# Second layer's modulation, norms and first projection moved into the end of the first layer

## The chip, the core and the metric

The kernel runs on one core of one Trainium2 chip. The core's engines run side by side and wait for each other by semaphores: TensorE (PE, with its weight loads as PEld), VectorE (DVE), ScalarE (ACT), GpSimd (POOL) and SyncE (SP, which here issues most of the DMAs). The metric is device time in microseconds; less is better.

## What is computed

Two layers over 512 tokens (256 context, 256 latent) of width 1024, all float32. The part of a layer's beginning and end that matters here, from the reference:

```python
mod = split(silu(c) @ w_ada + b_ada)            # shift, scale, gate of both sub-layers, for context and latent tokens
h   = rms_norm(x, g_pre) * (1 + scale) + shift  # first sub-layer's input
p   = h @ w_in                                  # one projection: attention A, z, xBC, dt, recurrence, attention D
... four mixers, w_out, residual ...
y   = routed_experts(tokens, top 8 of 64) + shared expert
x   = x + gate * rms_norm(y, g_post)            # end of the layer; the second layer starts from this x
```

In the second layer only the latent tokens are carried to the end, since the output is the latent stream alone; z is then needed for tokens 256 to 511 only, dt for all.

## The kernel before

Both layers are one Python loop over `l`; each pass writes one block of five instruction streams, one for each engine, and a barrier of all engines stands between the passes. Nothing moves over that barrier but DMAs already issued. The order on each engine is the order of the code.

**Start of a layer.** DVE normalizes the four tiles of 128 tokens (L1610, L1612: H = X times 1/rms). PE turns H so that the channels lie on partitions (`transposes`, L1076; 32 transposes of 128x128), ACT copies them to HT (L770). PE multiplies silu(c) by the first 2048 columns of w_ada in four pieces of 512 (`ada_piece`, L1086); DVE copies the rows (L1620), PE turns them (L1107), DVE makes scale and shift (MC), and then multiplies HT in place (L1641). PE then projects: piece `P_PROJ + 0` is z and dt, 264 columns for each of four tiles, or the 8 columns of dt alone for the two context tiles of the second layer (L1123); `P_PROJ + 1` and `+ 2` are the recurrence's and the SSD's channels (L1126); attention's pieces follow. ACT copies each result from its PSUM bank (L832 for z, L835 for the recurrence). The weights come over a ring of three buffers that SP fills. ACT also issues some 30 small DMAs with the layer's parameters: nine row parameters first (L787), then, from L794 to L815, the others, router_w last; the semaphore `act_par` counts these.

**End of the first layer.** The expert loop takes two units of 32 rows at a time: up (L1388), turn (L1454), down (L1413). ACT copies the results to YSB (L1023) and POOL scatters them to `yrows` in DRAM (L740). When the last scatter has landed SP reads everything back in 16 loads of 1 MB (L619; four tiles of four loads, nine buffers YK that lie over the weight ring). Of each load DVE adds one half (L2105) and PE the other, by diagonal weights (L1595, two banks in turn). After a tile's fourth load DVE adds PE's sum (L2114). ACT then squares and sums (L1051, L1053), and DVE's `finish` multiplies by gate and 1/rms and adds to X (L2078, L2081, L2083); for tiles 0 to 2 it stands behind the second load of the next tile. ACT also squares the new X for the next layer's norm (L1056, L1060, L1062). While the last loads are used SP fetches three pieces of the next layer's w_ada into the ring (L626).

Of the kernel before, what the change touches and what calls it, by code (L numbers as in the profile page):

```python
# [20 lines left out]
P = 128  # L21
# [41 lines left out]
def build(nc, I, out):  # L63
    ctx = ExitStack()
    with ctx:
# [200 lines left out]
        DG = at(rHT + 2048, NT, TOPK - KV_DVE, P)  # L266
# [10 lines left out]

        sems = []
# [141 lines left out]
        v_end = sem("v_end")  # L420
        nums = [s.num for s in sems]
# [14 lines left out]
        def slot_of(n):  # L436
            return n % 3
# [3 lines left out]
        def landed(n):  # L441
            k = slot_of(n)
            layer = 16 * sum(d for m, d in enumerate(dmas_of) if slot_of(m) == k)
            return sp_land[k], l * layer + 16 * sum(d for m, d in enumerate(dmas_of[:n + 1]) if slot_of(m) == k)
# [55 lines left out]
        for l in range(DEPTH):  # L500
          last = l == DEPTH - 1
          TS = (2, 3) if last else (0, 1, 2, 3)
          NTS = len(TS)
# [17 lines left out]
          with nc.Block() as block:  # L521

            @block.sync
            def _(sp):
# [4 lines left out]
                for n in range(N_STATIC):  # L529
                    k = slot_of(n)  # L530
                    if n >= 3:
                        sp.wait_ge(*done_of[n - 3])
# [68 lines left out]
                load_down(NE - 1, NSLOT - 1)  # L601
                for k in range(NSLOT):
# [17 lines left out]
                if not last:  # L620
                    w_next = lay("w_ada", l + 1).rearrange("(p c) n -> p c n", c=8)
                    for k in range(3):
# [3 lines left out]
                        sp.dma_start(at(ring[k], 8, 512), w_next[:, :, k * 512:(k + 1) * 512]).then_inc(sp_land[k], 16)  # L626
# [9 lines left out]
            def _(pool):  # L636
                pool.memset(RAD1, 0.0).then_inc(pool_clr, 1)
# [125 lines left out]
            def _(act):  # L763
# [17 lines left out]
                r = 0  # L781
                for name, rows, pat in (("lru_conv_w", 8, "j (k p) -> (j k) p"), ("lru_conv_b", 2, "(k p) -> k p"),
# [4 lines left out]
                    act.dma_start(PR[r:r + rows, :], lay(name, l).rearrange(pat, p=P)[0:rows]).then_inc(act_pr, 16)  # L787
                    r += rows
                out_of_transposes(0, (0, 1, 2, 3))
# [37 lines left out]
                for o in range(20):  # L827
# [135 lines left out]
                for k in range(2):  # L963
# [3 lines left out]
                    act.activation(SHS[:, K0:], bank[2 + 2 * k][:, K0:], ACT.Silu).then_inc(a_sh, 1)  # L967
                for j in range(0 if last else 2 * NTS):
# [72 lines left out]
                else:  # L1041
                    act.wait_ge(pe_sh, 4)
# [4 lines left out]
                    for i, t in enumerate(TS):  # L1047
# [6 lines left out]
                        if i:  # L1054
                            act.wait_ge(v_end, i)
                            act.activation(HT[:, 2 * (i - 1):2 * i, :] if i == 1 else H[:, i - 1, :].rearrange("p (c n) -> p c n", c=2),  # L1056
                                           X[:, i - 1, :].rearrange("p (c n) -> p c n", c=2), ACT.Square,
                                           accum_out=SSX[:, i - 1:i]).then_inc(a_ss, 1)
# [1122 lines left out]
```

## Time and profile before

| | us |
|---|---|
| median of three runs | 1929.11 (1929.11 to 1932.59) |
| the profiled execution | 1934.48, of which its span 1932.6 |
| expert loop of the first layer ends (last down matmul) | 1038.3 |
| read-back to the barrier | 1042.1 to 1097.4 |
| second layer's start up to its first channel matmul | 1097.4 to 1143.5 |

Times in the profile count from the span's start. In a row of the order in time the first number is the start, the second the length; rows of one kind that follow each other are merged ("x24"), and the bracket says how long the engine sat idle before and who ended that. A float32 matmul with 512 columns stands as two rows of PE. [...]

### The profile page before, as it was taken

Reading aid. Unit: us, or ns where it says so; the run is one execution under the profiler, and the core shown is the slowest. Engines: PE = TensorE matmul, PEld = TensorE weight load, DVE = VectorE, ACT = ScalarE, POOL = GpSimd, SP = SyncE. Lnnn points to the kernel's source line nnn. Section 1 sums busy time; section 2 is a strip of 40 time slices with the busy share of each in tenths; the row PEclk is TensorE's granted clock in tenths of the full one; section 3 lists DMA queues with packets and bytes.
Section 4 is the critical chain, followed back from the end, with each engine's and each line's share of the span. In section 5 each row is a group of like instructions: output and inputs, shape, how many; then the busy total and the mean of one; then the engine's idle time right before and its main releaser. Section 6 shows DMA issues by size and latency. Waiting matters only on the chain. (4 is left out here: it accounts for less than half of the span.)

```text
span 1932.6 us, 40105 instructions
## 1 busy us (share of the span) xinstructions
PE 1731.1 (90%) x12249; PEld 733.9 (38%) x12250; DVE 843.7 (44%) x2841; ACT 590.7 (31%) x1223; POOL 243.7 (13%) x252
## 2 busy tenths in 40 slices
PE   5999789888989999889996689979789999999996
PEld 4545554432323333323332355545423333333332
DVE  2255683454544555445553625655422323232222
ACT  2142372222323333323333204234122222222322
POOL 0002300102222222222221000230000000000000
PEclk9999799999999999999998879979899999999998
DMA  9314710557999999998964863471579999999991
GB/s 340 106 65 158 279 68 1 196 210 281 403 410 413 403 403 398 413 401 341 377 270 174 326 208 109 150 287 35 207 287 414 401 368 409 414 414 413 413 389 75
DMA packets 155291, 552.19 MB, mean 286 GB/s; under 512 B 20840, under 2 KB 25676, under 8 KB 138328
## 3 DMA queue, kind: packets, MB, share of 16 engines
q1 hardware_dynamic: 132704, 507.10, 67.1%
q0 software_dynamic: 15824, 42.18, 5.8%
q10 hardware_dynamic: 6696, 1.98, 0.5%
q8 instruction: 47, 0.77, 0.2%
q14 instruction: 20, 0.16, 0.0%
HBM read 535.59 MB, written 24.25 MB: 290 GB/s over the span
## 5 line engine op out<-in xcount | busy, mean ns | idle before, releaser
L1388 PE MATMUL bank<-arena 128*32 128x512 f32 x4064 | 501.7, 611 | 33.6 <-issue 18.2
L1413 PE MATMUL bank<-arena 128*32 128x512 f32 x2032 | 249.7, 606 | 24.5 <-issue 23.1
L1388 PEld LDWEIGHTS bank<-arena 128*32 128x32 f32 x4064 | 111.5, 111 | 243.4 <-issue 225.8
L1965 DVE COPY arena<-arena 128x12 bf16 (+1 forms) x260 | 51.4, 198 | 243.2 <-issue 242.4
L2020 DVE TENSOR_TENSOR arena<-arena,bank 64x512 f32<-64x512 f32 x127 | 86.5, 681 | 161.7 <-ACT arena L988 159.8
L1011 ACT ACTIVATE arena<-bank 128x128 f32<-128x128 f32 x127 | 35.2, 277 | 374.0 <-PE bank L1454 374.0
L1023 ACT ACTIVATE arena<-bank 128x512 f32<-128x512 f32 x127 | 75.8, 597 | 222.7 <-PE bank L1413 222.7
L1123 PE MATMUL bank<-arena 128*128 128x512 f32 (+3 forms) x384 | 133.8, 508 | 3.3 <-DVE arena L1641 3.0
L740 POOL DMA_INDIRECT yrows<-arena x80 | 81.1, 1013 | 411.6 <-ACT arena L1023 411.6
L1413 PEld LDWEIGHTS bank<-arena 128*32 128x32 f32 x2032 | 57.0, 109 | 148.2 <-issue 143.7
L1378 PEld LDWEIGHTS bank<-arena 128*128 128x128 f32 x508 | 71.3, 210 | 106.8 <-issue 101.5
L988 ACT ACTIVATE arena<-bank 64x512 f32<-64x512 f32 x127 | 75.6, 595 | 100.7 <-PE bank L1388 100.7
L1126 PE MATMUL bank<-arena 128*128 128x512 f32 (+1 forms) x256 | 100.0, 552 | 0.0
L1123 PEld LDWEIGHTS bank<-arena 128*128 128x128 f32 x384 | 78.4, 213 | 56.7 <-issue 47.1
L1378 PE MATMUL bank<-arena 128*128 128x128 f32 x508 | 95.0, 310 | 1.0 <-DMA arena<-hrows,arena 1.0
L725 POOL DMA_INDIRECT arena<-hrows,arena x81 | 82.8, 1022 | 90.4 <-DVE arena L1995 53.0
L1449 PE MATMUL bank<-arena 64*128 64x512 f32 x376 | 93.4, 615 | 0.7 <-ACT arena L1023 0.7
L1371 PE MATMUL bank<-arena 128*64 128x512 f32 x376 | 91.8, 610 | 0.0
L1295 PE MATMUL bank<-arena 128*128 128x512 f32 x192 | 82.9, 593 | 1.1 <-DVE arena L1813 1.1
L1086 PE MATMUL bank<-arena 128*2 128x192 f32 (+2 forms) x1280 | 52.9, 326 | 31.3 <-DMA arena<-in_w_ada 25.8
L1454 PEld LDWEIGHTS bank<-arena 64*128 64x128 f32 x254 | 39.4, 201 | 109.1 <-issue 109.1
L2022 DVE TENSOR_TENSOR arena<-arena 64x256 f32<-64x256 f32 x127 | 53.1, 418 | 62.2 <-ACT arena L992 62.2
(338 smaller groups left out, 2006.5 us busy)
## 6 DMA issues: line engine op xcount, KB each, us to landing
arena<-in_exp_w_gate SPq DMA_DIRECT2D x128, 1024.0 KB, 10.5
arena<-in_exp_w_up SPq DMA_DIRECT2D x128, 1024.0 KB, 13.5
arena<-in_exp_w_down SPq DMA_DIRECT2D x128, 1024.0 KB, 12.5
arena<-in_w_ada SPq DMA_DIRECT2D x10, 3072.0 KB, 12.7
arena<-in_w_ada SPq DMA_DIRECT2D x8, 2048.0 KB, 14.1
arena<-in_w_in SPq DMA_DIRECT2D x8, 2048.0 KB, 9.4
arena<-yrows SPq DMA_DIRECT2D x16, 1024.0 KB, 18.4
arena<-in_w_out SPq DMA_DIRECT2D x4, 2048.0 KB, 9.9
```

The lines of the kernel that those rows point to most:

```text
L725: pool.indirect_dma_start(out=XG[k], out_offset=None, in_=hrows, in_offset=bass.IndirectOffsetOnAxis(ap=GIX[k], axis=0), bounds_check=2 * ...
L740: pool.indirect_dma_start(out=yrows, out_offset=bass.IndirectOffsetOnAxis(ap=SIXS[u], axis=0), in_=YSB[u], in_offset=None, bounds_check=2 ...
L1023: act.activation(YSB[0 if last else u], bank[2][:, :], ACT.Copy).then_inc(a_y, 1)
L1123: ins = pe.matmul(bank[o % 4][:, c0:width], HT[:, c, tile_of(j)], w[:, c, c0:], start=(c == 0), stop=(c == 7))
L1126: ins = pe.matmul(bank[o % 4][:, c0:], w[:, c, tile_of(j)], HT[:, c, c0:], start=(c == 0), stop=(c == 7))
L1295: ins = pe.matmul(bank[2 * t + hf][:, :], MT[:, c, tile_of(t)], w[:, c, :], start=(c == 0), stop=(c == 7))
L1371: ins = pe.matmul(bank[4][SLOTS * h:SLOTS * h + SLOTS, :], OHF[:, i, :], HM[:, i, h * 512:(h + 1) * 512], start=(i == 0), stop=(i == 1))
L1378: ins = pe.transpose(bank[4][:, c * P:(c + 1) * P], XG[par][:, c:512:4], IDENT)
L1388: ins = pe.matmul(bank[0][r:r + UNIT, :], XGT[:, c, hh, un, :], wv[un][:, :, hh, c, :], start=(c == 0), stop=(c == 3))
L1413: ins = pe.matmul(bank[2][r:r + UNIT, :], HIDT[:, c, UNIT * un:UNIT * un + UNIT], wv[un][:, c, cg * 512:(cg + 1) * 512], start=(c == 0), s ...
L1449: ins = pe.matmul(bank[acc[i][cg]][:, :], OHW[r, i, :], YSB[0][r, :], start=False, stop=False)
L2020: dve.tensor_tensor(HL[0:64, :], HL[0:64, :], bank[0][0:64, :], ALU.add).then_inc(v_gu, 1)
```

## The change

1. **Modulation.** Behind the last expert's loads SP fetches four pieces of the second layer's w_ada, the first into MOD (free there) and one into each of three expert buffers as its up weights are used. PE multiplies piece 0 between the last two down blocks and pieces 1 to 3 behind the loop, then turns the rows; DVE copies them and makes MC. The nine row parameters of the second layer are issued by ACT in the first layer, after the shared expert's silu.
2. **Norms and turning.** Inside the read-back DVE normalizes tile i-1 behind the third load of tile i (`norm_next`); PE turns it (`turn_next`) at the same place; ACT makes its own square root for each tile and copies the turned tile with scale and shift in one step. For the last tile half of that is DVE's.
3. **First projection.** SP fetches z's and dt's weights ahead of the read-back. `project_next` is run by PE behind the read-back: tiles 0 and 1 (dt alone), tile 2, and, when its norm and turning are done, tile 3. ACT copies the four results.
4. The second layer then begins with `P_PROJ + 1`, whose weights, and those of the two pieces after it, are fetched in the place of w_ada's pieces. Its ring starts one buffer further. DG, the diagonal weights, lies elsewhere.

```diff
@@ SP, end of the expert loop, and read-back
                 load_down(NE - 1, NSLOT - 1)
+                if not last:
+                    for i in range(N_NEXT):
+                        if i:
+                            sp.wait_ge(pe_gu, blocks_up_to(NE - N_NEXT + i) + 1)
+                            sp.sem_inc(sp_go, 1)
+                        sp.dma_start(at(next_at[i], 8, 512), w_next[:, :, i * 512:(i + 1) * 512]).then_inc(sp_nad[i], 16)
...
                 if not last:
+                    sp.wait_ge(pe_piece, N_ADA + 1)
+                    wz = at(rMOD, 8, 264)
+                    sp.dma_start(wz[:, :, 0:256], p_next[:, :, C_Z:C_Z + 256]).then_inc(sp_nz, 16)
+                    sp.dma_start(wz[:, :, 256:264], p_next[:, :, C_DT:C_DT + 8]).then_inc(sp_nz, 16)
...
+                        if n in (0, 3):
+                            sp.wait_ge(pe_piece, N_ADA + 2 + n // 3)
...
-                        sp.dma_start(at(ring[k], 8, 512), w_next[:, :, k * 512:(k + 1) * 512]).then_inc(sp_land[k], 16)
+                        c0 = (C_LRU, C_XBC, C_A)[k]
+                        sp.dma_start(at(ring[k], 8, 512), p_next[:, :, c0:c0 + 512]).then_inc(sp_land[slot_of(P_PROJ + 1 + k)], 16)
@@ ACT, read-back of tile i
-                        act.activation(H[:, 0, :], YS[:, t, :], ACT.Square, accum_out=SS[:, t:t + 1]).then_inc(a_fs, 1)
+                        act.activation(JUNK, YS[:, t, :], ACT.Square, accum_out=SS[:, t:t + 1]).then_inc(a_fs, 1)
...
+                        act.wait_ge(v_end, i + 1)
+                        act.activation(JUNK, X[:, t, :], ACT.Square, accum_out=SSX[:, t:t + 1]).then_inc(a_ss, 1)
+                        act.wait_ge(a_ss, SS0 + 2 * i + 1)
+                        act.activation(SSTDX[:, t:t + 1], SSX[:, t:t + 1], ACT.Sqrt, bias=EPSC, scale=1.0 / DM).then_inc(a_ss, 1)
+                        for hh in range(2):
+                            if i == NTS - 1 and hh == 0:
+                                continue
+                            act.wait_ge(pe_tr, 8 + 2 * NTS + 2 * i + hh + 1)
+                            for q in range(4):
+                                c = 4 * hh + q
+                                ins = act.activation(HT[:, c, tile_of(t)], bank[6 + hh][:, q * P:(q + 1) * P], ACT.Identity,
+                                                     scale=MC[:, 8 + c, t // 2:t // 2 + 1], bias=MC[:, c, t // 2:t // 2 + 1])
+                            ins.then_inc(a_tr, 1)
+                    for j in range(NT):
+                        act.wait_ge(pe_pj, 20 + j + 1)
+                        z0 = 0 if j >= 2 else 256
+                        act.activation(Z[:, j, z0:264], bank[j][:, z0:264], ACT.Copy).then_inc(a_pj, 1)
@@ PE
+                    if not last and k == 0:
+                        next_piece(0)
...
+                    for i in range(1, N_NEXT):
+                        next_piece(i)
+                    turn_mods((v_ada, N_ADA + 4), 2)
+                    def turn_next(t):
+                        for hh in range(2):
+                            pe.wait_ge(v_h, 4 + NTS + t + 1)
+                            if t:
+                                pe.wait_ge(a_tr, 8 + 2 * NTS + 2 * t - 1 + hh)
+                            for q in range(4):
+                                ins = pe.transpose(bank[6 + hh][:, q * P:(q + 1) * P], H[:, t, (4 * hh + q) * P:(4 * hh + q + 1) * P], IDENT)
+                            ins.then_inc(pe_tr, 1)
...
                         ins.then_inc(pe_kd, 1)
+                        if i and k == 2:
+                            turn_next(i - 1)
+                    pe.wait_ge(sp_nz, 32)
+                    pe.wait_ge(v_yk, NTS - 1)
+                    project_next(0)
+                    project_next(1)
+                    pe.wait_ge(v_yk, NTS)
+                    project_next(2)
+                    turn_next(NT - 1)
+                    project_next(NT - 1)
@@ DVE
+                    def norm_next(t):
+                        dve.wait_ge(a_ss, SS0 + 2 * t + 2)
+                        link(dve.reciprocal(RSTD[:, t:t + 1], SSTDX[:, t:t + 1]))
+                        dve.tensor_scalar(H[:, t, :], X[:, t, :], RSTD[:, t:t + 1], None, ALU.mult).then_inc(v_h, 1)
...
                         if i and k == 1:
                             finish(i - 1)
+                        if i and k == 2:
+                            norm_next(i - 1)
```

Where the instructions stand then. PE in the read-back, third and fourth load of tile 1 (`sp_yk6`, `sp_yk7`) and the first of tile 2; before:

```order
L1595 MATMUL bank2<-arena 128x512 [waits sp_yk6]
L1595 MATMUL bank3<-arena 128x512
L1595 MATMUL bank2<-arena 128x512 [waits sp_yk7]
L1595 MATMUL bank3<-arena 128x512
L1595 MATMUL bank0<-arena 128x512 [waits v_yk,sp_yk8]
L1595 MATMUL bank1<-arena 128x512
```

and now, with the eight transposes of tile 0 (L1672) between them, which wait for DVE's `v_h`:

```order
L1696 MATMUL bank2<-arena 128x512 [waits sp_yk6]
L1696 MATMUL bank3<-arena 128x512
L1672 MATMUL bank6<-arena 128x128 [waits v_h]
L1672 MATMUL bank6<-arena 128x128 x3
L1672 MATMUL bank7<-arena 128x128 [waits v_h]
L1672 MATMUL bank7<-arena 128x128 x3
L1696 MATMUL bank2<-arena 128x512 [waits sp_yk7]
L1696 MATMUL bank3<-arena 128x512
```

The fourth load's matmuls now stand behind the wait for tile 0's norm.

DVE in the same stretch, from the second load of tile 1 to the sum of tile 1; before:

```order
L2105 SCALAR_TENSOR_TENSOR arena<-arena 128x1024 [waits v_kd,sp_yk5]
L2078 RECIPROCAL arena<-arena 128x1 [waits a_fs]
L2081 SCALAR_TENSOR_TENSOR arena<-arena 128x1024 [waits pool_gate2,v_q]
L2083 TENSOR_TENSOR arena<-arena 128x1024 [waits v_q]
L2105 SCALAR_TENSOR_TENSOR arena<-arena 128x1024 [waits v_kd,sp_yk6]
L2105 SCALAR_TENSOR_TENSOR arena<-arena 128x1024 [waits v_kd,sp_yk7]
L2114 TENSOR_TENSOR arena<-arena,bank2 128x512 [waits pe_kd,v_kd]
L2114 TENSOR_TENSOR arena<-arena,bank3 128x512
```

and now:

```order
L2240 SCALAR_TENSOR_TENSOR arena<-arena 128x1024 [waits v_kd,sp_yk5]
L2196 RECIPROCAL arena<-arena 128x1 [waits a_fs]
L2199 SCALAR_TENSOR_TENSOR arena<-arena 128x1024 [waits pool_gate2,v_q]
L2201 TENSOR_TENSOR arena<-arena 128x1024 [waits v_q]
L2240 SCALAR_TENSOR_TENSOR arena<-arena 128x1024 [waits v_kd,sp_yk6]
L2230 RECIPROCAL arena<-arena 128x1 [waits a_ss]
L2231 TENSOR_SCALAR arena<-arena 128x1024 [waits v_q]
L2240 SCALAR_TENSOR_TENSOR arena<-arena 128x1024 [waits v_kd,sp_yk7]
L2251 TENSOR_TENSOR arena<-arena,bank2 128x512 [waits pe_kd,v_kd]
L2251 TENSOR_TENSOR arena<-arena,bank3 128x512
```

Two instructions (the norm of tile 0, which waits for ACT's `a_ss`) have come between the third and the fourth load.

PE at the border of the layers, the second layer's z and dt projection (four tiles) and first channel matmul; before, all behind the barrier:

```order
L1123 MATMUL bank0<-arena 128x8 [waits v_hm,sp_land1]
L1123 MATMUL bank0<-arena 128x8 [waits v_hm] x7
L1123 MATMUL bank1<-arena 128x8 x8
L1123 MATMUL bank2<-arena 128x264 x8
L1123 MATMUL bank3<-arena 128x264 x8
L1126 MATMUL bank0<-arena 128x512 [waits a_pj,sp_land2]
```

and now, ahead of the barrier (L531, L1116), behind the read-back's last matmul:

```order
L1696 MATMUL bank3<-arena 128x512
L1684 MATMUL bank0<-arena 128x8 [waits a_tr,v_yk,sp_nz]
L1684 MATMUL bank0<-arena 128x8 x7
L1684 MATMUL bank1<-arena 128x8 [waits a_tr]
L1684 MATMUL bank1<-arena 128x8 x7
L1684 MATMUL bank2<-arena 128x264 [waits a_tr,v_yk]
L1684 MATMUL bank2<-arena 128x264 x7
L1672 MATMUL bank6<-arena 128x128 [waits a_tr,v_h]
L1672 MATMUL bank6<-arena 128x128 x3
L1672 MATMUL bank7<-arena 128x128 [waits a_tr,v_h]
L1672 MATMUL bank7<-arena 128x128 x3
L1684 MATMUL bank3<-arena 128x264 [waits v_hm,a_tr]
L1684 MATMUL bank3<-arena 128x264 x7
L531 UNCONDITIONAL_BRANCH
L1116 UNCONDITIONAL_BRANCH [waits barrier_Pool_Activation_PE_DVE_SP_release]
L1186 MATMUL bank0<-arena 128x512 [waits a_pj,sp_land2]
```

Tile 3's turning stands between the projections of tiles 2 and 3, and the channel matmul is the first instruction behind the barrier.

## Rows read from the trace of the kernel before

**Rows 1.** The page's DMA issues: KB each, median us from issue to landing.

```profile
arena<-in_w_ada SPq DMA_DIRECT2D x8, 2048.0 KB, 14.1
```

**Rows 2.** In order of time: layer border and start of the second layer.

```profile
1095.62 0.30 ACT L1062 ACTIVATE arena<-arena 128x4 f32<-128x4 f32 x1
1097.41 0.52 POOL L637 MEMSET arena<- 128x512 f32 x1 [56.62 <-DMA yrows<-arena]
1097.67 4.01 DVE L1612 TENSOR_SCALAR arena<-arena 128x1024 f32<-128x1024 f32 x4
1106.56 5.42 PE L1086 MATMUL bank<-arena 128*2 128x128 f32 x192
1143.46 44.86 PE L1126 MATMUL bank<-arena 128*128 128x512 f32 x128
```

**Rows 3.** In order of time: the expert loop's end and the read-back's start.

```profile
1031.12 1.92 PE L1413 MATMUL bank<-arena 128*32 128x512 f32 x16 [1.56 <-issue]
1035.66 2.65 PE L1413 MATMUL bank<-arena 128*32 128x512 f32 x16 [2.24 <-issue]
1042.14 28.11 SPq L619 DMA_DIRECT2D arena<-yrows  x16
1047.89 10.05 PE L1595 MATMUL bank<-arena 128*128 128x512 f32 x16 [9.59 <-DMA arena<-yrows]
```

**Rows 4.** In order of time: read-back, tile 1, and the ends of the others.

```profile
1062.36 1.28 DVE L2081 SCALAR_TENSOR_TENSOR arena<-arena 128x1024 f32<-128x1024 f32 x1
1063.68 1.23 DVE L2083 TENSOR_TENSOR arena<-arena 128x1024 f32<-128x1024 f32 x1
1064.82 2.67 DVE L2105 SCALAR_TENSOR_TENSOR arena<-arena 128x1024 f32<-128x1024 f32 x2
1065.84 1.98 PE L1595 MATMUL bank<-arena 128*128 128x512 f32 x4 [0.53 <-DMA arena<-yrows]
1067.93 1.29 DVE L2114 TENSOR_TENSOR arena<-arena,bank 128x512 f32<-128x512 f32 x2 [0.44 <-PE bank L1595]
1069.25 1.06 ACT L1051 ACTIVATE arena<-arena 128x1024 f32<-128x1024 f32 x1 [7.12 <-DVE arena L2114]
1070.43 0.29 ACT L1053 ACTIVATE arena<-arena 128x1 f32<-128x1 f32 x1
1088.84 1.28 DVE L2114 TENSOR_TENSOR arena<-arena,bank 128x512 f32<-128x512 f32 x2 [0.72 <-PE bank L1595]
```

**Rows 5.** In order of time: four transposes, and an ACT copy of 128x128 from PSUM.

```profile
1014.50 0.75 PE L1378 MATMUL bank<-arena 128*128 128x128 f32 x4
1013.61 0.28 ACT L1011 ACTIVATE arena<-bank 128x128 f32<-128x128 f32 x1 [2.87 <-PE bank L1454]
```

**Rows 6.** In order of time: ACT's copies of dt and z.

```profile
1133.64 0.18 ACT L832 ACTIVATE arena<-bank 128x8 f32<-128x8 f32 x1 [3.24 <-PE bank L1123]
1140.10 0.39 ACT L832 ACTIVATE arena<-bank 128x264 f32<-128x264 f32 x1 [6.28 <-PE bank L1123]
1143.66 0.39 ACT L832 ACTIVATE arena<-bank 128x264 f32<-128x264 f32 x1 [3.17 <-PE bank L1123]
```

**Rows 7.** Busy time of stretches: PE, PEld, DVE, ACT, POOL, granted clock, DMA share, GB/s.

```profile
1091.50:1092.00 0.50, 0.00 (x0) 0.00 (x0) 0.30 (x2) 0.50 (x2) 0.00 (x0) 0.50 1.04 385
1130.00:1134.00 4.00, 4.00 (x18) 3.94 (x19) 0.00 (x0) 0.35 (x2) 0.00 (x0) 0.50 0.86 279
```

**Rows 8.** In order of time: the second layer's parameters, who waits, a convolution, the gates.

```profile
1106.67 0.32 ACTq L794 DMA_DIRECT2D arena<-in_b_ada  x1
1122.30 1.60 ACTq L815 DMA_DIRECT2D arena<-in_router_w  x1
1136.86 0.17 DVE L1644 TENSOR_SCALAR arena<-arena 128x4 f32<-128x4 f32 x1 [7.24 <-DMA arena<-in_router_w]
1151.73 2.33 DVE L1660 SCALAR_TENSOR_TENSOR arena<-arena 128x512 f32<-128x512 f32 x3
1188.15 7.03 PE L1137 MATMUL bank<-arena 128*128 128x512 f32 x16
```

More of the change, by code:

```diff
@@ L443, in landed @@
             layer = 16 * sum(d for m, d in enumerate(dmas_of) if slot_of(m) == k)
-            return sp_land[k], l * layer + 16 * sum(d for m, d in enumerate(dmas_of[:n + 1]) if slot_of(m) == k)
+            m0 = P_PROJ + 1 if l else 0
+            return sp_land[k], l * layer + 16 * sum(d for m, d in enumerate(dmas_of[:n + 1]) if m >= m0 and slot_of(m) == k)
         def lay(name, l):
@@ L824, in heads_from @@
                     act.activation(QKV[g][:, j, 256:512], b[:, 256:512], ACT.Copy).then_inc(a_pj, 1)
-                for o in range(20):
+                for o in range(4 if last else 0, 20):
                     act.wait_ge(pe_pj, o + 1)
@@ L1041, in _ @@
                 else:
[L1042 removed]
+                    act.wait_ge(v_hid, tail * 2 + 2)
+                    act.wait_ge(v_ix, tail * 2 + 3)
                     for t in TS:
@@ L1553, in _, with next_piece @@
                 in_slots(slot, step, last_up)
+                def next_piece(i):
+                    pe.wait_ge(sp_nad[i], 16)
+                    w = at(next_at[i], 8, 512)
+                    for c in range(8):
+                        for j in range(4):
+                            ins = pe.matmul(bank[next_bank[i]][32 * j:32 * j + 2, 0:P], SILC[:, c, :], w[:, c, P * j:P * j + P],
+                                            start=(c == 0), stop=(c == 7))
+                    ins.then_inc(pe_piece, 1)
                 for k in range(2):
@@ L1585, in _, with project_next @@
                 else:
+                    pe.wait_ge(v_ix, tail + 3)
+                    pe.sem_inc(pe_go, 1)
+                    for i in range(1, N_NEXT):
+                        next_piece(i)
+                    pe.wait_ge(v_ada, N_ADA + 3)
+                    turn_mods((v_ada, N_ADA + 4), 2)
[7 more added lines that the diff above has]
+                            ins.then_inc(pe_tr, 1)
+                    def project_next(j):
+                        if j < NT - 1:
+                            pe.wait_ge(a_tr, 8 + 2 * NTS + 2 * j + 2)
+                        else:
+                            pe.wait_ge(a_tr, 8 + 2 * NTS + 2 * NT - 1)
+                            pe.wait_ge(v_hm, 18)
+                        c0 = 0 if j >= 2 else 256
+                        w = at(rMOD, 8, 264)
+                        for c in range(8):
+                            ins = pe.matmul(bank[j][:, c0:264], HT[:, c, tile_of(j)], w[:, c, c0:], start=(c == 0), stop=(c == 7))
+                        ins.then_inc(pe_pj, 1)
                     pe.wait_ge(a_dg, 1)
@@ L1607, in link @@
                     dve.wait_ge(v_q, count[0])
-                dve.wait_ge(a_ss, 5)
-                link(dve.reciprocal(RSTD, SSTDX))
-                for t in range(NT):
-                    dve.tensor_scalar(H[:, t, :], X[:, t, :], RSTD[:, t:t + 1], None, ALU.mult).then_inc(v_h, 1)
+                if l == 0:
+                    dve.wait_ge(a_ss, 5)
+                    link(dve.reciprocal(RSTD, SSTDX))
+                    for t in range(NT):
+                        dve.tensor_scalar(H[:, t, :], X[:, t, :], RSTD[:, t:t + 1], None, ALU.mult).then_inc(v_h, 1)
+                else:
+                    dve.sem_inc(v_h, NT)
+                    dve.sem_inc(v_ada, N_ADA1)
                 def ada_rows(i):
@@ L2097, in _ @@
                 else:
+                    dve.wait_ge(pe_gu, tail * 2 + 3)
+                    dve.memset(RAD1, 0.0).then_inc(pool_clr, 1)
+                    dve.wait_ge(pool_clr, 10)
+                    for i in range(N_NEXT):
+                        dve.wait_ge(pe_piece, N_ADA + i + 1)
+                        for j in range(4):
+                            r = slice(32 * j, 32 * j + 2)
+                            ins = dve.tensor_copy(RAD1[r, i, :], bank[next_bank[i]][r, 0:P])
+                        ins.then_inc(v_ada, 1)
+                    modulation(2)
+                    dve.sem_inc(v_hm, 1)
+                    def norm_next(t):
+                        dve.wait_ge(a_ss, SS0 + 2 * t + 2)
+                        link(dve.reciprocal(RSTD[:, t:t + 1], SSTDX[:, t:t + 1]))
+                        dve.tensor_scalar(H[:, t, :], X[:, t, :], RSTD[:, t:t + 1], None, ALU.mult).then_inc(v_h, 1)
                     dve.wait_ge(a_sd, 2 * NTS)
```

129 lines of the change are left out of this document (83 added, 46 removed), and 8 rows, old and new, of the table r.

## The prediction, made blind

> **What bounds the kernel now.** I read the order in time around the border of the layers, since the change touches nothing else. The read-back is paced by its loads: PE spends 1.98 us on a load and then waits for the next one, DVE 1.34 us, and a tile's sum follows the one before it by 10.45 us (1067.93 to 1088.84 over two tiles) [rows 4]. Then comes a serial stretch in which almost nothing overlaps: finish, ACT's square and root, and from ACT's last row (1095.92) 1.5 us of barrier; behind it norm, turning, w_ada's pieces, modulation and the z projection, until the first channel matmul starts at 1143.46 [rows 2]. So 46.0 us of the second layer (1097.41 to 1143.46) lie on the path, with PE either waiting or at half clock (0.50 in 1130 to 1134) [rows 2, 7]. From 1143.46 on PE runs without a break to the gates at 1188.15 [rows 2, 8]. My mark is the start of that channel matmul: what it moves by is the change in time, if nothing behind it gives some back.
>
> **What is removed.** All 46.0 us behind the barrier except its first 0.2 us. The same work comes back ahead of it, in four terms.
>
> **Term 1, modulation: +1.8 us.** A piece of w_ada is 64 rows of PE, 5.42/3 = 1.8 us [rows 2]. Piece 0 stands between the last two down blocks and delays the last one, its scatter and so the read-back by up to 1.8 us; PE idles 2.24 us there [rows 3], but that idle time is the branch behind ACT's copy, which stays, so I take all of it (bounds: 0.5 to 2.5). Pieces 1 to 3 (5.4 us) and their turning run between the last down (ends 1038.3) and the first load (1047.9 before) [rows 3], while scatter and load are under way. SP's first read needs piece 1's product, at 1038.3 + 1.8 + 1.8 = 1041.9, two microseconds ahead of the scatter's landing (1042.14 + 1.8). The last piece is released at the latest by the last up block, before 1031.1 [rows 3]; with 14.1 us to land [rows 1] it is there at 1045, in time. MC's few small DVE instructions and the DMA issues on SP and ACT lie in stretches where those engines wait. z's and dt's weights (about 1 MB) go ahead of the read-back on the same queue, in the same gap.
>
> **Term 2, the read-back: +8.1 us.** The order shows that the matmuls of a tile's fourth load now stand behind the transposes, these behind DVE's norm, and that behind ACT's root. This closes a loop from one tile's sum to the next. From the start of a sum: sum 1.29, two loads 2.67, reciprocal 0.2, then 1.28 and 1.23 to the new X; ACT's square (1.18, from 1069.25 to 1070.43) and root 0.29, under which DVE's third load (1.34) hides; reciprocal 0.2 and norm 4.01/4 = 1.0; eight transposes at 0.75/4, 1.5; the fourth load's matmuls 1.98 [rows 2, 4, 5]. That is 12.8 us, with hand-overs 12.9 against 10.45: 2.45 us for tile 2 and again for tile 3. Tile 1 gets the chain once from its new X (1064.91): + 1.47 + 1.2 + 1.5 + 1.98 = 1071.1 against 1067.93, 3.2 us. So the last sum starts at 1088.84 + 8.1 = 1096.9. ACT's eight copies of a turned tile (0.28 each, 2.2 us [rows 5]) fall into its idle time (7.12 us ahead of a square [rows 4]).
>
> **Term 3, TensorE's clock: +1.7 us here.** By the order PE is busy for three loads (5.9 us) and then waits until 9.3 us after the sum: about 3.4 us idle in each tile. The granted clock was down to 0.50 by 1091.5, 2.7 us after the last read-back matmul (1088.8) [rows 4, 7]. At half clock the fourth load's 1.98 us and the transposes' 1.5 become at most twice as long; the loads of tile 0, which began at half clock behind a pause of 9.59 us, took 10.05 us for four, 2.5 each [rows 3]. I take 1.7 us for a tile that is hit. None of the three tiles can be hit, or all (0 to 5.1); I take one. The last sum then starts at 1098.6 and ends at 1099.9.
>
> **Term 4, the tail.** DVE and ACT first: 1.47, finish 2.7, 1.47 and norm 1.2 put tile 3's norm at 1106.8. PE meanwhile, from 1098.6, projects tiles 0 and 1 and tile 2. At half clock these took 3.4 (up to 1133.64) and 6.5 us (to 1140.10), the last tile 3.6 at full clock (to 1143.66) [rows 6]; half of 3.4 is 1.7. So PE is free between 1105.6 and 1111.9; I take the middle, 1108.8, which is later than the norm. Then turning 1.5, four copies 1.2, tile 3's projection 3.6 to 6.5 (I take 5.0), z's copy 0.4, barrier 1.5, PE's start 0.2: 1118.6. With term 1, 1120.4. The channel matmul starts after a pause; if PE is at half clock for as long as tile 2's projection was (6.5 us), this costs up to 3 us, and I take 1.5: 1121.9.
>
> **The sum.** 1143.5 - 1121.9 = 21.6 us gained. The profiled execution took 1934.48 us, which would be 1912.9; it lies 5.4 us above the median of 1929.11, and against that the forecast is 1907.5. All clocks full: the last sum at 1096.9, norm at 1105.1, then 1.5 + 1.2 + 3.6 + 2.1 and term 1: 1115.3, a gain of 28.2, 1900.9. All at half: sum at 1102.0, PE free at 1115.3, then 1.5 + 1.2 + 6.5 + 2.1 + 1.8 + 3: 1131.4, a gain of 12.1, 1917.0.
>
> [...]
>
> **The rivals.**
> A. *Half clock throughout*, as just worked out: 1917. For it: the same projections ran at 0.50 before [rows 7]. Against: the read-back's own fourth loads ran 1.98 us with pauses of 0.53 us [rows 4], and the pauses get longer, not the work less. 0.17.
> B. *The read-back hides everything*: if the transposes don't hold up the fourth load, the last sum stays at 1088.84, norm at 1097.0, mark at 1107.2; a gain of 36.3, 1893. Against: the order puts the wait in front of the fourth load. 0.08.
> C. *The mark doesn't move much*: the channel weights, now fetched as the read-back's buffers come free, land late, or SP's first read waits for piece 1. Each microsecond of piece 1 behind 1043.9 delays the read-back by one; it would take some 18 us to come within 0.2%. A load is 14.1 us and its slack larger. 0.04, about 1929.
> D. *Slower: the parameters lose their cover.* ACT's issues behind L794 last from 1106.67 to 1123.9, 17.2 us, and DVE's first use waited for router_w until 1136.86, 39.5 us behind the barrier, free of charge, since PE brought the first channel result later still [rows 2, 8]. Now channels start at once. ACT can copy from about 19.4 us on; PE wants its first bank back after four results, 64 of the 128 matmul rows or some 21 us: just hidden. The convolutions (2 x 2.9 us) must be done for the gates, 44.9 us behind the channels' start [rows 2, 8]. So parameters up to 39 us behind the barrier are free, and each later microsecond costs one; from 39 + 21.6 = 61 us on the kernel is slower than before. They took 39.5 with 8 MB of weights in their way, most of which are now fetched ahead, so 33 is likelier. At 25 us beyond the limit: 1933. 0.05.
>
> **How the numbers follow.** Forecast 0.66 (1901 to 1917), A 0.17, B 0.08, C 0.04, D 0.05. The range runs from 1898 to 1920: it takes in the forecast's bounds and A, and leaves out B, C and D. 0.2%, 3.9 us, is about what a measurement of this kernel can tell from no change. Faster by more than that: forecast, A, B, 0.91; within it: C, 0.04; slower: D, 0.05.
>
> **What would show it.** Right: behind the barrier no norm, turning or w_ada rows, and the first channel matmul within a microsecond; sums of tiles 1 to 3 some 13 us apart; PE waiting for DVE's norm in the read-back; the barrier about 20 us later than 1097.4, near 1119; the stretch from the first channel matmul to the gates still 45 us. Wrong: sums 10.4 us apart (B), projections of 6.5 us and 0.50 throughout (A), the first load later than 1050 (C), PE or ACT waiting for the parameters behind the barrier (D).

## The result, and the profile after

| | before | after |
|---|---|---|
| median, us | 1930.85 (1929.11 to 1934.41) | 1906.88 (1905.12 to 1911.77) |
| ratio | | 0.9881, 95% interval 0.9858 to 0.9903 |
| profiled execution, and its span | 1934.48, 1932.6 | 1905.12, 1903.3 |
| last two down blocks: start to start | 4.54 | 5.96 |
| last down block: start until ACT takes it | 2.69 | 6.23 |
| next to last down block to first read-back load | 16.77 | 21.70 |
| first load to last sum (both starts) | 40.95 | 49.54 |
| last sum to first channel matmul (the mark) | 54.62 | 17.85 |
| mark to gates | 44.69 | 44.77 |

The changed kernel is 24 us faster by the medians; the forecast was 21.6. The two profiled executions differ by 29.4 us, but of that 4.8 lie ahead of the change: the next to last down block starts at 1031.12 before [rows 3] and at 1026.28 after. From that block to the mark it is 112.34 us before and 89.09 after: 23.25 us, which is the figure to hold against the forecast. Behind the gates another 1.3 us differ. Rows come from one execution of each kernel, and executions of one kernel lie up to 11 us apart, so rows show where time goes, and which kernel is faster is told by the medians and their intervals.

The expert loop's end and the read-back's start after, in order of time (start, length, engine, line), where [rows 3] shows before:

```profile
1026.28 1.92 PE L1474 MATMUL bank<-arena 128*32 128x512 f32 x16 [1.73 <-issue]
1028.01 1.94 PE L1621 MATMUL bank<-arena 128*2 128x128 f32 x64
...
1032.24 3.48 PE L1474 MATMUL bank<-arena 128*32 128x512 f32 x10 [1.91 <-issue]
1037.35 1.06 PE L1474 MATMUL bank<-arena 128*32 128x512 f32 x6 [1.63 <-issue]
1037.84 5.82 PE L1621 MATMUL bank<-arena 128*2 128x128 f32 x192
...
1047.98 1.98 PE L1696 MATMUL bank<-arena 128*128 128x512 f32 x4 [2.36 <-DMA arena<-yrows]
```

Piece 0 (L1621, 64 rows) stands where it should and takes 1.94 us. What the eye should stop at is the last down block: one run of 16 rows in 2.65 us before, two pieces with 1.63 us of "issue" between them now. The first load is no earlier than before (1047.89), although the next to last block starts 4.8 us earlier: the last row of the loop ends at 1038.41, and it ended at 1038.31 before.

The read-back after, in order of time, where [rows 4] shows before: the turn (L1672), the fourth load's matmuls behind it (L1696, two of 512 columns in four rows), the sums (L2251) and the norm of tile 3 (L2231).

```profile
1057.74 1.28 DVE L2251 TENSOR_TENSOR arena<-arena,bank 128x512 f32<-128x512 f32 x2 [0.83 <-PE bank L1696]
1067.23 1.09 PE L1672 MATMUL bank<-arena 128*128 128x128 f32 x8 [1.92 <-DVE arena L2231]
1070.15 1.28 DVE L2251 TENSOR_TENSOR arena<-arena,bank 128x512 f32<-128x512 f32 x2 [1.78 <-PE bank L1696]
1079.22 1.09 PE L1672 MATMUL bank<-arena 128*128 128x128 f32 x8 [3.07 <-DVE arena L2231]
1083.83 1.29 DVE L2251 TENSOR_TENSOR arena<-arena,bank 128x512 f32<-128x512 f32 x2 [3.47 <-PE bank L1696]
1092.90 1.11 PE L1672 MATMUL bank<-arena 128*128 128x128 f32 x8 [4.02 <-DVE arena L2231]
1093.83 3.58 PE L1696 MATMUL bank<-arena 128*128 128x512 f32 x4
1097.52 1.28 DVE L2251 TENSOR_TENSOR arena<-arena,bank 128x512 f32<-128x512 f32 x2 [3.48 <-PE bank L1696]
1104.83 0.75 DVE L2231 TENSOR_SCALAR arena<-arena 128x1024 f32<-128x1024 f32 x1
```

The loop of the forecast stands there in the brackets: PE waits for DVE's norm, then DVE waits for PE's fourth load. The sums are 12.41, 13.68 and 13.69 us apart.

PE's windows in the same stretch (length, busy time, granted clock, DMA share, GB/s; full clock here is a granted 1.00, half clock 0.50):

```profile
1068.00:1070.00 2.00, 2.00 (x8) 1.00 1.03 412
1080.00:1082.00 2.00, 2.00 (x6) 0.55 1.03 414
1094.00:1096.00 2.00, 2.00 (x4) 0.50 0.91 335
```

The fourth load of tile 1 runs at a granted clock of 1.00, those of tiles 2 and 3 mostly at 0.50.

The border, in order of time, where [rows 2 and 6] show before:

```profile
1097.22 9.01 PE L1684 MATMUL bank<-arena 128*128 128x8 f32 x48
1106.06 1.04 PE L1672 MATMUL bank<-arena 128*128 128x128 f32 x8
1108.69 3.83 PE L1684 MATMUL bank<-arena 128*128 128x264 f32 x16 [1.60 <-ACT arena L1108]
1115.37 44.93 PE L1186 MATMUL bank<-arena 128*128 128x512 f32 x128 [2.85 <-ACTq L824]
1160.14 7.03 PE L1198 MATMUL bank<-arena 128*128 128x512 f32 x16
```

No norm, turning or piece of w_ada is left behind the barrier; POOL's first instruction there is at 1114.81, and 0.56 us later the channel matmul starts.

### The profile page after: what moved, and what is told of

Read it like the earlier page. It is cut to its first block and busy times, and to the rows that moved or that the text cites. A ratio compares the mean times of both kernels' runs of the same rounds, so it can differ in the third digit from the quotient of the medians.

```text
span 1903.3 us, 40150 instructions
## 1 busy us (share of the span) xinstructions
PE 1717.1 (90%) x12249; PEld 726.7 (38%) x12250; DVE 836.3 (44%) x2833; ACT 597.9 (31%) x1246; POOL 241.8 (13%) x251
## 5 line engine op out<-in xcount | busy, mean ns | idle before, releaser
L1060 ACT ACTIVATE arena<-bank 128x512 f32<-128x512 f32 x127 | 75.9, 597 | 226.3 <-PE bank L1474 226.3
L1183 PE MATMUL bank<-arena 128*128 128x512 f32 (+2 forms) x320 | 115.3, 523 | 1.4 <-DVE arena L1759 1.4
L1439 PEld LDWEIGHTS bank<-arena 128*128 128x128 f32 x508 | 71.3, 210 | 108.8 <-issue 103.5
L1183 PEld LDWEIGHTS bank<-arena 128*128 128x128 f32 x320 | 63.3, 199 | 51.7 <-issue 47.0
L1012 ACT ACTIVATE arena<-bank 128x512 f32<-128x512 f32 x127 | 75.9, 598 | 14.6 <-PE bank L1439 7.8
```

The costliest lines, as they stand in the source:

```text
L1012: act.activation(XGT, bank[4][:, :].rearrange("p (c h u s) -> p c h u s", c=4, u=2, h=2), ACT.Copy).then_inc(a_xe, 1)
L1183: ins = pe.matmul(bank[o % 4][:, c0:width], HT[:, c, tile_of(j)], w[:, c, c0:], start=(c == 0), stop=(c == 7))
L1439: ins = pe.transpose(bank[4][:, c * P:(c + 1) * P], XG[par][:, c:512:4], IDENT)
```

## The experiments

All start from the changed kernel, and their ratios are to the kernel before.

**Is the turn the pace of the read-back?** In `turn_late` it moves behind the fourth load.

```diff
-                        if i and k == 2:
+                        if i and k == 3:
                             turn_next(i - 1)
```

> In the read-back loop TensorE turns the earlier tile behind the fourth load's matmuls instead of behind the third's; the norm on VectorE stays where it is. Theory 1 (the forecast's chain: norm, turn, fourth load, sum): with the turn out of it the sums come 10.4 to 11.7 us apart, not 12.4, 13.7 and 13.7, the fourth load's matmuls run as soon as it has landed, and first to last sum takes 31 to 35 us instead of 39.8: the time falls by 5 to 8 us, to about 1900. Theory 2: the pace is that of VectorE, which has the norm and its wait for ScalarE's root in each tile: spacing stays at 12 or more and the time falls by under 2 us. Against both: ScalarE makes its eight copies of a turned tile ahead of the next sum's square, so that a turn 1 to 2 us later makes the next tile's end wait; it would show as an idle stretch of VectorE of 1 to 1.5 us ahead of the reciprocal on line 2196.

1898.57 us, ratio 0.9836 (0.9813 to 0.9859). The same rows:

```profile
1054.51 1.28 DVE L2251 TENSOR_TENSOR arena<-arena,bank 128x512 f32<-128x512 f32 x2 [0.83 <-PE bank L1696]
1062.66 1.98 PE L1696 MATMUL bank<-arena 128*128 128x512 f32 x4 [0.58 <-DMA arena<-yrows]
1064.48 1.04 PE L1672 MATMUL bank<-arena 128*128 128x128 f32 x8
1065.18 1.28 DVE L2251 TENSOR_TENSOR arena<-arena,bank 128x512 f32<-128x512 f32 x2
1075.94 1.28 DVE L2251 TENSOR_TENSOR arena<-arena,bank 128x512 f32<-128x512 f32 x2
1086.49 1.28 DVE L2251 TENSOR_TENSOR arena<-arena,bank 128x512 f32<-128x512 f32 x2
1090.31 0.16 DVE L2196 RECIPROCAL arena<-arena 128x1 f32<-128x1 f32 x1 [2.53 <-ACT arena L1095]
```

Sums 10.67, 10.76 and 10.55 us apart, 31.98 in all for 39.78. PE waits for loads alone, the granted clock is 1.00 in all windows from 1054 to 1090, and the norm, still in its place on DVE, costs the sums nothing. So both the 12.4 and the clock came from the wait in front of the fourth load. The cost on the other side is there too: ACT's copies make DVE wait 2.53 us for the last square and root, 1.54 without the edit.

**Does PE's wait pull the clock down?** In `warm` it is filled with matmuls that nothing reads.

```diff
                         if i and k == 2:
+                            if i == 1:
+                                pe.wait_ge(v_hm, 17)
+                            for w in range(4 if i == 1 else 5):
+                                pe.matmul(bank[4][:, :], DG[:, TS[i], k, :], DG[:, TS[i], :, :], start=True, stop=True)
                             turn_next(i - 1)
```

> Extra matmuls that nothing reads (4 of 128x512 for tile 1, 5 each for tiles 2 and 3, into a free bank) stand on TensorE ahead of each turn in the read-back loop; the output is not touched. Theory 1: the fourth load's matmuls of tiles 2 and 3 take 3.5 us instead of 1.98 because TensorE was idle for 3 us ahead of the turn and the granted clock fell; with the wait filled they take 2.0 at full clock, sums come 12.4 us apart throughout, and the time falls by 2 to 3 us. Theory 2: the clock falls whatever TensorE does there, or the extra work stands in the way: the fourth load's matmuls stay at 3.5 us, sums 13.7 to 14.5 us apart, the time unchanged or up to 2 us longer.

1905.01 us, 0.9872 (0.9848 to 0.9897). PE's windows over the fourth loads of tiles 2 and 3, which were at 0.55 and 0.50:

```profile
1080.00:1082.00 2.00, 2.00 (x12) 1.00 1.01 403
1092.00:1094.00 2.00, 2.00 (x12) 1.00 1.05 385
```

The clock is 1.00 in every window from 1054 to 1098, and the sums of tiles 2 and 3 come 12.08 and 12.03 us apart instead of 13.7. Each tile hit by the half clock had cost 1.3 to 1.7 us (against tile 1's 12.41, and against these). For tile 1 the edit costs 1.3 us, 13.70 for 12.41: its four matmuls take 3.60 us and end behind the norm. By its medians the run is not to be told from the changed kernel; the finding rests on the rows. Over these fourth loads the pair of traces, one execution each, shows 0.55 and 0.50 with the wait and 1.00 with it filled. A wait of a given length does not always end in half clock: ahead of tile 1's turn PE is idle for 1.92 or 1.93 us in the changed kernel, in `piece_late` and in `params_late`, and the fourth load behind it runs at 1.00 in the first and at 0.50 for the most part in the other two (sums 12.41, 13.88 and 14.11 us apart).

**What tears the last down block?** Two theories: the projection's weight loads, which piece 0 releases and which fill the DMA queues just then (share 1.00 in 1034 to 1036), or piece 0's code between the blocks. `wz_late` takes the loads away and `piece_late` the piece, `combo` both (together with two edits of the read-back), and `loads_back` is `combo` with the same loads put back as copies that nothing reads.

```diff
# wz_late: SP, the two loads of wz now behind the 16 read-back loads
-                    sp.dma_start(wz[:, :, 0:256], ...)
-                    sp.dma_start(wz[:, :, 256:264], ...)
                     for n in range(KV_DVE * NTS):
...
+                    sp.dma_start(wz[:, :, 0:256], ...)
+                    sp.dma_start(wz[:, :, 256:264], ...)
# piece_late: PE
-                    if not last and k == 0:
-                        next_piece(0)
...
-                    for i in range(1, N_NEXT):
+                    for i in range(N_NEXT):
                         next_piece(i)
# loads_back: SP, in combo; extra lies in DRAM; in part
+                    sp.wait_ge(a_y, first * 2 + 3)
+                    sp.dma_start(extra[:, :, 0:256], p_next[:, :, C_Z:C_Z + 256]).then_inc(sp_nz, 16)
+                    sp.dma_start(extra[:, :, 256:264], p_next[:, :, C_DT:C_DT + 8]).then_inc(sp_nz, 16)
```

> The two loads of the first projection's weights (1.03 MB in all, lines 628 and 629) are issued behind the sixteen read-back loads instead of ahead of them; all else as in the changed kernel. Theory 1: in the changed kernel these loads, in flight from 1030.1 to 1037.8 us, hold up TensorE in the last down block, which takes 6.2 us in two pieces there and 2.65 in one before; so it is whole again (about 2.7 us), the first read-back load's matmuls come 18 to 18.7 us behind the start of the block ahead of it instead of 21.7, and the time falls by about 3.3 us, to some 1903. Theory 2: the block is torn by the code that now stands between the two blocks, whatever the DMA queues do: 21.7 us as before the edit, no change of the time. Against both, a loss: the weights land after the last tile is turned and the projection waits for them, up to 3 us slower.

> The first of the four modulation pieces (64 matmuls, 1.94 us) stands behind the last down block with the three others instead of ahead of it. Forecast's own term: the chain from the down block before it to the first read-back load gets shorter by its 1.8 to 1.9 us, and nothing else changes. Theory 1 (the two weight loads, which wait for this piece, hold up the last down block): they now start behind that block, so the chain gets shorter by 4.5 to 5 us, from 21.7 to 16.8 to 17.2, as in the kernel before. Theory 2 (the code between the blocks tears the last one, loads or not): with no code between them also about 5 us, so this run alone does not part it from theory 1; the run with the loads moved does. Rival: the four pieces in a row end 2 us later than the read-back can start, which then waits for the second piece: no change.

> The kernel with all four edits, and in it 1.03 MB of extra loads that nothing reads: the same source rows as the projection's weights, copied to a free place in memory as soon as ScalarE has taken the next to last down block out of its bank, so that they fill the queues while the last block runs; there is no code of TensorE between the blocks. This is the part of the square that was missing (piece between the blocks or not, loads in flight or not). Theory 1 (the loads hold up TensorE's next 16 KB of instructions): that packet lands some 2 us behind the last block's start instead of 0.2 to 0.4 ahead of it, the block lasts 5.5 to 6.5 us until ScalarE takes it out instead of 2.0 with all four edits, and the first read-back load comes 3.5 to 4.5 us later than its 16.8 us. Theory 2 (only the code of the piece tears the block): 2.0 to 3.6 us, as without the loads.

Medians: `wz_late` 1909.5 (0.9887, 0.9866 to 0.9908), `piece_late` 1908.42 (0.9881, 0.9859 to 0.9903), `loads_back` 1901.62 (0.9840, 0.9812 to 0.9868). Neither edit alone gains. The block's length, from its start until ACT takes it, how long PE is idle between its rows, and the place of the packet of queue q8 that lands next to it (q8 is the view's "instruction" queue, 47 packets and 0.77 MB in the changed kernel, 16 KB each; the place is to half a microsecond, against the block's start):

| between the blocks | loads in flight | runs | length, us | idle inside, us | packet, us |
|---|---|---|---|---|---|
| piece 0 | yes | after, turn_late, warm, turn_order, params_late | 6.0 to 6.7 | 1.6 to 3.1 | +2.0 to +2.3 |
| piece 0 | no | wz_late | 4.4 | none | -0.3 |
| nothing | yes | loads_back | 3.2 | none | +2.0 |
| nothing | no | piece_late, combo, turn_piece, combo_tail | 2.0 to 3.6 | none | -0.4 to +0.4 |

The granted clock falls to 0.50 within this block in most runs, the kernel before among them, and it accounts for the spread in the last line: 1.99 us in `combo` at 1.00 throughout, 3.60 in `turn_piece` at 0.50. It does not make the gap. In `turn_order` the clock stood at 1.00 up to 1041.5, and the block was torn and took 6.24 us:

```profile
1035.85 1.90 PE L1481 MATMUL bank<-arena 128*32 128x512 f32 x10 [1.98 <-issue]
1040.86 1.18 PE L1481 MATMUL bank<-arena 128*32 128x512 f32 x6 [3.12 <-issue]
```

In all five runs of the first line the gap stands behind the tenth of the 16 rows. In `loads_back` there is none:

```profile
1036.48 3.19 PE L1487 MATMUL bank<-arena 128*32 128x512 f32 x16 [2.23 <-issue]
```

Such a packet in the DMA queues' view (packets, MB, share) of after, 1034.50 to 1035.00:

```profile
q1 hardware_dynamic: 141, 0.14, 81.2%
q0 software_dynamic: 20, 0.04, 21.1%
q8 instruction: 1, 0.02, 12.2%
```

and of `wz_late`, 1034.00 to 1034.50, where its companions on q1 are missing:

```profile
q0 software_dynamic: 14, 0.03, 17.8%
q8 instruction: 1, 0.02, 11.7%
```

Both theories fall as I put them. With the loads in flight the packet of instructions lands some 2 us later, in each of six executions, as theory 1 said; but alone they leave the block whole, and its 3.24 us (`loads_back`, at half clock from 1037.0 on) are no more than the clock explains. The code alone makes no gap either; its 4.4 us lie 0.8 above the longest block without code, so it may cost something by itself. Theory 2's number for `wz_late` came out (22.08 for 21.7, no gain), but not its reason, as the block was not torn. The gap takes both, the code between the blocks and the loads. My reading is that PE waits within the block for q8's packet, which the loads make late, and that the code between the blocks moves into the block the place where the packet is needed. That is argued from these times alone: the profile shows no link between q8 and PE nor which instruction waited, and each of the two mixed cases is one execution.

Why the two edits alone gain nothing is seen further down the chain. In `wz_late` the block is 1.9 us shorter, but the last scatter took 4.16 us to SP's first read (1040.13 to 1044.29) instead of 2.36, and the first load stands 22.08 us behind the block ahead; why the scatter took longer no run shows. In `piece_late` the loads have moved in front of the read-back, and its first load takes 7.4 us from its issue instead of 5.7; besides, the next to last block fell to half clock there and took 3.35 us instead of 1.92: 20.84.

**All of it.** `turn_order` has the late turn and, on ACT, the copies of a turned tile behind the next tile's square and root; `turn_piece` adds the edit of `piece_late`, `combo` that of `wz_late` too, and `combo_tail` turns tile 3 ahead of tile 2's projection.

```diff
# turn_order, ACT; copies(i) holds the eight copies
+                        if i:
+                            copies(i - 1)
                         act.wait_ge(v_end, i + 1)
# combo_tail, PE
-                    project_next(2)
                     turn_next(NT - 1)
+                    project_next(2)
```

> The turn stands behind the fourth load's matmuls, as in the run before it, and ScalarE makes the eight copies of a turned tile behind the square and root of the next tile's sum instead of ahead of them. Theory: ahead of the reciprocal that ends the last tile VectorE waited 2.53 us for ScalarE with the turn late, 1.54 with it early, so 1 us comes back there and 0.2 us ahead of tile 2's; sums stay 10.5 to 10.8 us apart, since these are paced by the loads, 2.56 us each; time 1 us below the run with the turn alone. Rival: the copies now stand ahead of the square of the next tile's tokens, and the norm of that tile comes up to 1 us later: sums 10.8 to 11.5 apart, no gain.

> The same without the move of the weight loads, so that they are in the queues ahead of the read-back (1.03 MB, some 2.6 us at the 400 GB/s of that stretch). Theory: the last down block is whole (2.5 to 2.7 us), but the first read-back load lands 2 to 2.6 us later than in the run with all four edits, 19.5 to 20.8 us behind the block ahead, and the time is 2 to 2.6 us above it. Rival: the loads and the read-back share the queues without loss: the same time as with all four.

> All four edits: turn behind the fourth load, ScalarE's copies behind the next square, the first modulation piece behind the last down block, and the projection's two weight loads behind the read-back loads. Theory of the loads and the code: with neither the loads in flight nor code between the blocks the last block takes 2.5 to 2.7 us, the first read-back load's matmuls come 16.8 to 18 us behind the start of the block ahead (16.8 before the change, 21.7 in it), sums 10.5 to 10.8 apart: 4 us below the run with the turn and the order alone, near 1894. Rival: the weights now land in competition with the last read-back loads and the next layer's three loads, and the projection waits for them: no gain over that run.

> All four edits, and the last tile is turned ahead of the third tile's projection instead of behind it. With all four edits its norm was done at 1097.9 us and its turn came at 1101.4, behind the projections, and TensorE then waited 1.6 us for ScalarE's copies. Theory: the copies now lie beside the third tile's projection, the 1.6 us are gone, and TensorE at most waits 1 to 2 us for the norm: the end of the last sum to the first channel matmul takes 17.5 to 18.5 us instead of 19.3, the time is 1 to 2 us below the run with all four. Rival: TensorE's wait for the norm puts its clock down for the projections: no gain.

| | median, us | ratio (95%) | block to first load | first to last sum | last sum to mark |
|---|---|---|---|---|---|
| after | 1906.88 | 0.9881 (0.9858 to 0.9903) | 21.70 | 39.78 | 17.85 |
| turn_late | 1898.57 | 0.9836 (0.9813 to 0.9859) | 22.09 | 31.98 | 18.20 |
| turn_order | 1903.16 | 0.9868 (0.9851 to 0.9885) | 23.27 | 31.92 | 20.08 |
| turn_piece | 1903.27 | 0.9850 (0.9826 to 0.9873) | 19.96 | 32.05 | 20.57 |
| combo | 1897.48 | 0.9851 (0.9829 to 0.9872) | 16.92 | 31.77 | 20.56 |
| combo_tail | 1897.87 | 0.9822 (0.9806 to 0.9837) | 17.41 | 31.82 | 20.65 |

`combo_tail` beats both kernels, by an interval that does not meet that of the changed one; among the variants the medians don't decide. By the rows `combo` has the loop's end of before (16.92 for 16.77) and the loads' pace, and gives 2.7 us back in the tail. `turn_piece` has the first load 3.0 us behind `combo`'s, near what was expected, but 1.6 of that is its last block at half clock. `turn_order`'s 23.27 holds a next to last block at half clock too (3.45 us for 1.92). The tail is where the other expectations fail. `turn_order` brings the 2.53 us of DVE back to 1.54, but then PE waits 1.90 us ahead of tile 2's projection for ACT's copies, which the edit has put behind the square; `turn_late` has no such gap. The projection then falls to half clock, as it does in `turn_late`:

```profile
1099.68 5.48 PE L1691 MATMUL bank<-arena 128*128 128x264 f32 x16 [1.90 <-ACT arena L1096]
```

In `combo` PE also waits 0.62 us for the weights that now land late. In `combo_tail` the turn no longer stands behind tile 2's projection, but PE is idle for 3.16 us until the norm is done (at 1096.17), and tile 2's projection starts only behind that:

```profile
1089.11 4.00 PE L1689 MATMUL bank<-arena 128*128 128x8 f32 x32 [0.64 <-DMA arena<-in_w_in]
1096.27 1.94 PE L1677 MATMUL bank<-arena 128*128 128x128 f32 x8 [3.16 <-issue]
1098.01 7.91 PE L1689 MATMUL bank<-arena 128*128 128x264 f32 x32
1108.76 46.63 PE L1193 MATMUL bank<-arena 128*128 128x512 f32 x128 [2.85 <-ACTq L824]
```

**Where would the kernel get slower?** `params_late` tries rival D's mechanism.

```diff
                 act.wait_ge(pool_clr, 3)
+                if l:
+                    act.wait_ge(pe_pj, 6)
```

> The changed kernel with the second layer's parameter loads held back until the second channel matmul group has run (a wait of ScalarE's queue for TensorE's sixth projection output, some 13 to 14 us behind the layer border). This is the mechanism of the rival on which the forecast would have ended slower: forecast's slack, 9 us in the trace (router weights land 24 us behind the border, and the first convolution that needs them would have to start by about 33) against a delay of 13.5 to 14 us: the convolutions and with them the gates come 3 to 6 us later, channel matmul to gates 48 to 51 us instead of 44.8, and the time rises by as much. Also TensorE would wait for a bank: ScalarE's first copy, behind the loads' issue, falls from 1131.2 to about 1145 where the bank is wanted at 1136. Rival: the loads' place has so much cover that 14 us move nothing: 44.8 us and the same time.

1921.83 us, 0.9949 (0.9928 to 0.9970): 15 us more than the changed kernel. Behind the mark (1121.90 here), in order of time:

```profile
1150.98 0.45 ACTq L852 DMA_DIRECT2D arena<-in_router_w  x1
1151.54 1.09 ACT L872 ACTIVATE arena<-bank 128x512 f32<-128x512 f32 x2 [31.79 <-issue]
...
1152.28 25.70 PE L1188 MATMUL bank<-arena 128*128 128x512 f32 x64 [9.50 <-ACT arena L872]
1177.82 7.03 PE L1200 MATMUL bank<-arena 128*128 128x512 f32 x16
```

ACT's first copy is 29.64 us behind the mark, 15.79 in the changed kernel (1131.16): a delay of 13.85 us. PE wanted the bank back after 64 rows, at 1142.78, and waited 9.50 us; so some 4.4 us of the delay were free. From mark to gates it is 55.92 us instead of 44.77. The other 3.9 us of this execution lie ahead of the mark, where the edit changes nothing (93.00 from the next to last block instead of 89.09): the first load came later and all three tiles fell to half clock. The mechanism is real. It decides at the bank, whose wait was expected at some 9 us, and not at the convolutions, whose 48 to 51 us were too low.

## Why the prediction was right, point by point, and where it was off

The sum was 21.6 us, and 23.25 were measured. The mechanism of the read-back was right, but that the total is so near is luck: misses of several microseconds in opposite directions make it up.

- **What bounds, and the mark.** Right. The gain was made ahead of the mark, and the stretch behind it, 44.7 us to the gates, stayed (44.77 in this execution).
- **Term 1 was mis-sized: +4.9 us, not +1.8,** beyond its bounds (0.5 to 2.5). The step that failed is that piece 0 delays the last block, its scatter and the read-back "by up to 1.8 us": the piece costs 1.42 us from start to start, but the block behind it became 3.54 us longer. PE's idle time ahead of that block did stay, 1.91 us for 2.24 [rows 3]; the rows put it down to "issue", and that it is a branch no run shows. The sentence that z's and dt's weights go ahead of the read-back "on the same queue, in the same gap" priced the loads at nothing. `loads_back` and `wz_late` show that neither the loads nor the piece tears the block alone.
- **Term 2, mechanism right, size near.** `turn_late` shows the wait in front of the fourth load: without it the sums are 10.7 us apart. With it 12.0 to 12.4 at full clock, against 12.9 of the forecast; norm and turn take 0.75 and 1.09 us, not 1.0 and 1.5.
- **Term 3, mechanism right, count off.** Two tiles were hit and not one, each for 1.3 to 1.7 us, against 1.7 for one; `warm` shows the cause. With the wait left in its place one tile was hit in `wz_late` (sums 12.32, 11.99, 13.55), two in `piece_late` (13.88, 13.27, 11.98) and three in `params_late`, so the count can't be told ahead. Terms 2 and 3 together: 8.6 us, forecast 9.8.
- **Term 4 was too long by 3.65 us** (17.85 from the last sum to the mark, forecast 21.5 with the half clock behind it). The norm came 8.06 us behind the sum's start, 8.2 forecast; but PE was free after 8.71 instead of 10.2, the last projection took 3.83 instead of 5.0, and the channel matmul ran at full clock from its first row, where I had put 1.5. That last is the luck of the execution: in six of the ten variants the clock fell to 0.50 within the matmul's first microseconds, and from mark to gates it took 46.3 to 46.5 us.
- **The rivals.** A: half clock throughout did not occur in the changed kernel. B, forecast at 1893, is what `turn_late` comes near to with 1898.57; the order of one line decided between it and the forecast. C: no load held up the channel matmul, and SP's first read did not wait for piece 1. D: rejected for this change (router_w was taken 23 us behind the barrier). `params_late` shows the cliff about 4.4 us away; it is PE's wait for a bank that ACT's issues keep from being copied, so the 39 us that D allowed were not the limit.
- **The clock.** A busy PE was not at full clock in 1130 to 1134: 4.00 of the 4.00 us busy, at 0.50 [rows 7]. So what the clock follows in general no run here shows; what is shown is that the wait in the read-back counted, for over the fourth loads of tiles 2 and 3 it was 0.55 and 0.50 in the changed kernel and 1.00 in `warm`.

So the total was off by only 1.7 us, as 3.1 us too little in term 1 stood against 1.2 and 3.65 too much in the others.

## What to carry to other kernels

When work is moved under a loop that is paced by loads, look at which instruction of the loop it stands in front of, not only at whether the engine has time: one line further down, the same turn left the sums at the pace of the loads, 10.7 us apart for 12.4 to 13.7, and cost a microsecond of waiting for ACT at the end. TensorE, when it is made to wait, can pay twice, once for the wait and once for the clock: behind waits of 3.07 and 4.02 us the fourth loads ran mostly at 0.50, and a tile hit so cost 1.3 to 1.7 us more. And a transfer put into an empty gap of the queues need not be free: here the loads (1.03 MB) and the code between the blocks tore a block together, 6.0 to 6.7 us long, that neither tore alone (3.2 and 4.4 us), so price the pair.

## What the runs showed of the hardware that I had not expected

- With 1.03 MB of loads in flight a 16 KB packet of instructions came 2 us behind the last block's start instead of near it, and where code stood between the blocks as well the block took 6.0 to 6.7 us instead of 2.0 to 3.6, at full clock too (`turn_order`).
- TensorE can be granted half clock while the profile has it busy without a gap, as in [rows 7] before. In `combo`, during the projections of the context tiles and tile 2 (rows of 8 and 264 columns):

```profile
1092.00:1094.00 2.00, 2.00 (x15) 0.67 1.06 392
1094.00:1096.00 2.00, 2.00 (x11) 0.50 1.05 387
1096.00:1098.00 2.00, 2.00 (x7) 0.50 1.05 385
```
